# A hybrid decoder layer on eight cores: more places for token tiles and output buffers, and another split of the last MLP block

### What is the reference?

```python
def _layer(x, ...):                       # D_MODEL 2048, prompt 4 x 2048 tokens, 128 sample tokens
    h = _rmsnorm(x, norm_pre_mix)         # x * rsqrt(mean(x^2) + eps) * w
    proj = h @ w_in                       # q, k, v, gate, a, b, u
    conv = sum(conv_w[j] * xp[:, j:j + L] for j in range(4))
    qkv = jax.nn.silu(conv)               # then l2norm of q and k
    o_a, s_new = core(q, k, v, g, beta, s0)      # delta rule: chunks (prompt) or tokens (sample)
    o_a = _rmsnorm(o_a, norm_gdn_out) * jax.nn.silu(gate)
    o_b = pooled(u) @ w_pool * pool_scale # trailing windows 2/4/8/16
    mix = concat([o_a, o_b]) @ w_out
    x = x + _rmsnorm(mix, norm_post_mix)
    hm = _rmsnorm(x, norm_pre_mlp)
    ff = square(relu(hm @ w_up)) @ w_down # 8192 wide
    return x + _rmsnorm(ff, norm_post_mlp), ...
```

### What does the change do?

Norm: nine tiles have a place from the start (before, three), and their loads are all issued on ScalarE's queue at once; tiles 9 to 15 follow as places come free. GpSimd multiplies a tile by the norm weight right after the square, and VectorE multiplies by the root, read from PSUM. SiLU is one ScalarE operation for the first 48 blocks (before, 24). The `fo` buffers are eight. A lane begins only after all sixteen tiles are scaled. Seven of the eight out units stay in SBUF between the first and the later token blocks; one is loaded again. The residual goes through five buffers, and x1 is written to `y_main` itself. At the end the tokens are split 384, 384, 272; the third part of group 6 is put off and done with that of group 7 in one PSUM group of 16 matmuls; the first two parts are added to `y_main` by an accumulating DMA, the third on VectorE.

```diff
+EBLK = ((0, 384), (384, 384), (768, 272))
-            s.update(silu=(len(fb) < 24), c0=c0, n=n, ...
+            s.update(silu=(len(fb) < 48), c0=c0, n=n, ...
...
+    def both():
+        for n4 in range(4):
+            for j in range(4):
+                x = group(dws[7][n4], st="down", i=len(down))
+                down.append(dict(bank=x["idx"], unit=dws[7][n4], G=7, f=n4 * 4 + j, j=j, b=2, new=False, both=dws[6][n4], part=EBLK))
...
+        if G < 6:
+            downs(G, (0, 1, 2), "units")
+        elif G == 6:
+            downs(G, (0, 1), "units", EBLK)
         else:
+            downs(G, (0, 1), "tokens", EBLK)
+    both()
...
+    chain = [(wo[4], "lane", 4), (wo[5], "lane", 5), (wo[6], "lane", 6), (wo[7], wo3, 0), (wo[3], wo[7], 0), (u0, "squares", 7), (u0 + 1, wo[0], 1), (u0 + 2, wo[1], 2),
+             (u0 + 3, wo[2], 3), (u0 + 4, wo[3], 0), (u0 + 5, u0 + 1, 1), (u0 + 6, u0 + 2, 2), (u0 + 7, u0 + 3, 3)]
+    for i, a_, b_ in chain + [(len(units) - 4 + q, "up", 8 + q) for q in range(4)]:
+        units[i]["after"], units[i]["buf"] = a_, b_
...
         if not at.get("SG%d" % hh):
             return False
-        if fk < (24, 48)[hh]:
+        if nx["sc"] < 16 or fk < (24, 48)[hh]:
             return False
...
-        xpb = [arena1[:, q * 2048:(q + 1) * 2048].rearrange("p (k t) -> p k t", k=16) for q in range(3)]
+        xb = [arena1[:, q * 2304:(q + 1) * 2304] for q in range(5)] + [a2f[:, q * 2048:(q + 1) * 2048] for q in range(4)]
+        XB = {0: 0, 1: 1, 2: 2, 3: 5, 4: 6, 5: 7, 6: 8, 7: 3, 8: 4, 9: 0, 10: 1, 11: 2, 12: 3, 13: 4, 14: 0, 15: 1}
+        fo += [wpl[:, q, :, :].rearrange("p c d -> p (c d)")[:, 0:352] for q in range(4)]
...
 # VectorE
             def norm_sc(i):
                 w = NW(i)
+                bk = nbank(i)
+                e.wait_ge(n_gx, i + 1)
+                e.wait_ge(n_bc, i + 1)
+                dst = hTp[:, :, 3 + 128 * i:131 + 128 * i] if i < 8 else hTm[:, :, 15 + 128 * (i - 8):15 + 128 * (i - 8) + w]
+                ins = e.tensor_tensor(out=dst, in0=xv(i), in1=bk[:, 128:128 + w].unsqueeze(1).to_broadcast([128, 16, w]), op=ALU.mult)
                 ins.then_inc(n_h, 1)
...
 # ScalarE, ahead of its loop
+            for i in range(9):
+                e.dma_start(out=xv(i), in_=(xp_d.ap()[i] if i < 8 else xm_d.ap()[0])).then_inc(n_x[XB[i]], 16)
...
 # GpSimd
+                elif it[0] == "N" and it[2] == "sq":
                     i = it[1]
+                    e.wait_ge(n_sq, i + 1)
+                    e.tensor_tensor(out=xv(i), in0=xv(i), in1=pvec[:, PV_PREMIX:PV_PREMIX + 16].unsqueeze(2).to_broadcast([128, 16, NW(i)]),
+                                    op=ALU.mult).then_inc(n_gx, 1)
...
+            for b in H2:
+                c0, n = EBLK[b]
+                for p in range(4):
+                    e.wait_ge(y_st, 4 * b + p + 1)
+                    e.dma_start(out=y_main.ap()[:, 4 * p:4 * p + 4, c0:c0 + n], in_=ffa[:, 4 * p:4 * p + 4, c0:c0 + n], accum_op=ALU.add).then_inc(y_oa, 16)
...
 # SyncE, the residual
+                    if q == 3:
+                        e.wait_ge(o_ss, 1)
+                    if q >= NXR:
+                        e.wait_ge(z_ad, q - NXR + 1)
+                    e.dma_start(out=xrs[q % NXR][:, 0:2 * n].rearrange("p (f t) -> p f t", f=2),
+                                in_=xr_d.ap()[:, 2 * p:2 * p + 2, c0:c0 + n]).then_inc(z_x[q % NXR], 16)
...
 # VectorE, the end
             end_ms(2)
             for p in range(4):
                 end_piece(2, p)
+                end_add(p)
```

More of the change, by code:

```diff
@@ L219, in tables @@
     block(None, "sp", 1, 0, 0, 0)
-    wo = [unit("in" if n8 < 4 else "out", base["out"] + n8) for n8 in range(8)]
-    for n8 in range(8):
+    wo = {}
+    for n8 in (3, 0, 1, 2, 4, 5, 6, 7):
+        wo[n8] = unit("in", base["out"] + n8)
+    for n8 in wo:
         for j in H2:
@@ L275, in group @@
         return b
-    wo[0:4] = [unit("out", base["out"] + n8) for n8 in range(4)]
+    wo3, wo[3] = wo[3], unit("out", base["out"] + 3)
     for n8, j, b in ([(n8, j, b) for n8 in range(4, 8) for b in (1, 2) for j in H2] + [(n8, j, b) for b in (1, 2) for n8 in range(4) for j in H2]):
@@ L290, in ups, with downs @@
             up.append(dict(bank=x["idx"], unit=ws[u4], G=G, fc=u4 * 2 + j, j=j, b=b, new=(j == 0 and b == 0)))
[L292 to L295, removed]
-        else:
[L297 to L306, removed]
+    dws = []
+    def downs(G, blks, order, part=BLK):
+        for n4, j, b in [(n4, j, b) for b in blks for n4 in range(4) for j in range(4)] if order == "tokens" else [
+                (n4, j, b) for n4 in range(4) for j in range(4) for b in blks]:
+            w = dws[G][n4]
+            x = group(w, st="down", i=len(down))
+            down.append(dict(bank=x["idx"], unit=w, G=G, f=n4 * 4 + j, j=j, b=b, new=(j == 0 and b == 0), both=None, part=part))
+    def both():
[3 more added lines that the diff above has]
+                down.append(dict(bank=x["idx"], unit=dws[7][n4], G=7, f=n4 * 4 + j, j=j, b=2, new=False, both=dws[6][n4], part=EBLK))
+    ups(0)
+    for G in range(8):
+        if G < 7:
+            ups(G + 1)
+        dws.append([unit("down", G * 4 + n4) for n4 in range(4)])
+        if G < 6:
+            downs(G, (0, 1, 2), "units")
+        elif G == 6:
+            downs(G, (0, 1), "units", EBLK)
+        else:
+            downs(G, (0, 1), "tokens", EBLK)
+    both()
     seq = lane_items()
@@ L483, in schedule @@
              (sn + 4, 0): ["plr"], (rl + 2, 0): ["dl"], (os_ + 2, 0): ["finA"], (os_ + 4, 0): ["fin"], (u3 + 4, 0): ["pl012"], (t0 + 1, 0): ["ssl", "pl3"]}
-    land = {0: 9.4, 1: 12.7, 2: 21.3}
+    land = dict(enumerate((9.4, 12.7, 21.3, 33.0, 42.0, 50.0, 56.0, 62.0, 68.0)))
     STEPS = ("sq", "ss", "dg", "bc", "sc")
@@ L503, in nready @@
         r = nt[BEFORE[st], i]
[L504 to L511, removed]
-                return None
+        if st == "ss" and i >= 2:
+            if ("sc", i - 2) not in nt:
+                return None
+            r = max(r, nt["sc", i - 2])
+        if st == "sc":
+            r = max(r, nt["gx", i])
         return r + HOP
@@ L527, in nplace @@
             t += 0.4
[L528 to L532, removed]
-        else:
[L534 to L540, removed]
+            nt[st, i] = t
+        else:
+            nt[st, i] = run("d", max(t, nt["bc", i], nt["gx", i]), 2.35, True)
+            j = {0: 9, 1: 10, 2: 11, 7: 12, 8: 13, 9: 14, 10: 15}.get(i)
+            if j:
+                land[j] = max(nt[st, i], land[j - 1]) + 7.0
             if i < 8:
@@ L692, in build_program @@
             FIRST.setdefault(s["unit"], s["k"])
-    ENDS = {u["endf"]: i for i, u in enumerate(UNITS) if u["kind"] == "in"}
+    WO = {s["ch"] // 2: s["unit"] for s in FB if s["kind"] == "o"}
+    ENDS = {UNITS[u["after"]]["endf"]: i for i, u in enumerate(UNITS) if i <= WO[7] and u["after"] not in (None, "lane")}
+    LANE0 = ORDER.index(("L", 0, 15, "OT")) + 12
     with ExitStack() as st:
@@ L842, in build_program @@
         o_ss = sem("o_ss")
-        z_x = [sem("z_x%d" % q) for q in range(3)]
+        z_x = [sem("z_x%d" % q) for q in range(5)]
         z_ms, z_rs, z_st, z_ad, z_sq, z_ss, z_h, z_y, z_y0 = (sem(x) for x in ("z_ms", "z_rs", "z_st", "z_ad", "z_sq", "z_ss", "z_h", "z_y", "z_y0"))
-        y_x = [sem("y_x%d" % q) for q in range(6)]
-        y_sq, y_on, y_st, y_adv, y_adp, y_o = (sem(x) for x in ("y_sq", "y_on", "y_st", "y_adv", "y_adp", "y_o"))
+        y_x = [sem("y_x%d" % q) for q in range(4)]
+        y_ms, y_rs, y_sq, y_on, y_st, y_ad, y_o, y_oa = (sem(x) for x in ("y_ms", "y_rs", "y_sq", "y_on", "y_st", "y_ad", "y_o", "y_oa"))
         NPOOL = 17
+        ELAG = 3
+        EMS, EPC = (None, 5, 3), (None, (6, 8, 10, 12), (4, 5, 6, 7))
         MS, MH = (0, 2, 3), (1, 4, 5)
-        OPL, UPL = (0, 3, 7, 8), (8, 8, 10, 12)
         OI = {(s["f"], s["b"]): i for i, s in enumerate(OUT)}
@@ L875, in blk, with eblk, weights @@
             return t[:, f, c0:c0 + n]
+        def eblk(t, f, b):
+            c0, n = EBLK[b]
+            return t[:, f, c0:c0 + n]
+        def weights(i):
+            u = UNITS[i]
+            return wall[u["buf"]], w_d[u["buf"]], 16 * u["use"]
         def osq(f, b):
@@ L903, in fo_need @@
         def fo_need(p, k):
-            n = sum(1 for i, kk in enumerate(CV) if kk <= k and i % 4 == p)
+            n = sum(1 for i, kk in enumerate(CV) if kk <= k and i % 8 == p)
             return 16 * n
@@ L1173, in ff @@
                     e.wait_ge(sm, c)
[L1174 to L1177, removed]
+                c0, n = s.get("part", BLK)[s["b"]]
+                steps = [(wt, src, kc) for kc in range(kn)]
+                if s.get("both") is not None:
+                    steps = [(weights(s["both"])[0], upT[0], kc) for kc in range(kn)] + steps
+                for x, (w_, r_, kc) in enumerate(steps):
```

(114 more changed lines are left out.)

192 lines of the change are left out of this document (78 added, 114 removed).

### Where does the old version spend its time?

One profiled execution on the slowest core, in us unless ns is written; L12 is line 12 of the kernel. 1 busy time (PEld: TensorE's weight loads), 2 busy tenths in 40 slices (PEclk: granted clock), 3 DMA queues, 4 the chain that ended last, 5 costly groups with the idle time before them and its releaser, 6 DMA issues.

```text
span 2096.4 us, 41970 instructions; the slowest of 8 cores (2066.3 to 2096.4 us)
## 1 busy us (share of the span) xinstructions
PE 1832.6 (87%) x14420; PEld 1235.7 (59%) x14420; DVE 1045.5 (50%) x2036; ACT 655.5 (31%) x1435; POOL 629.2 (30%) x686
## 2 busy tenths in 40 slices
PE   3857688889888898869896999999999999999984
PEld 2535456657555576636563666666666666666652
DVE  4748658875677666653143324141423233231467
ACT  2524356666455554435332210101010110101031
POOL 2525345555454765413314011111102020100012
PEclk9889789999999999879898999999999999999997
DMA  9386423333243433435577836354554555443646
GB/s 204 107 157 126 78 50 73 65 76 62 54 81 74 86 86 81 101 51 89 125 155 166 165 70 140 67 126 91 103 100 95 107 101 99 76 88 75 149 101 165
DMA packets 157386, 212.98 MB, mean 102 GB/s; under 512 B 50016, under 2 KB 141408, under 8 KB 141792
## 3 DMA queue, kind: packets, MB, share of 16 engines
q0 software_dynamic: 16160, 109.65, 30.5%
q1 hardware_dynamic: 141024, 100.65, 18.7%
HBM read 282.95 MB, written 38.27 MB: 153 GB/s over the span
## 4 chain that ended last, share of the span: by engine, by line
PE 68%; DVE 9%; DMA 8%; issue 6%; ACT 4%; POOL 3%; SPq 1%; DVEq 0%; ACTq 0%; POOLq 0%
PE pb L1176 43%; PE pb L1037 13%; DMA arena<-xr 3%; DMA sc_kT<-arena 2%; DVE arena L1323 2%; PE pb L1140 2%; DMA sc_vT<-arena 1%; DVE arena L1635 1%; PE pb L1138 1%; PE pb L1142 1%; DMA arena<-xp 1%; PE pb L1071 1%; POOL arena L2047 1%; DVE arena L1366 1%; PE pb L1016 1%
## 5 line engine op out<-in xcount | busy, mean ns | idle before, releaser
L1176 PE MATMUL pb<-hT,wbuf 128*128 128x347 bf16 (+1 forms) x3584 | 544.2, 314 | 6.0 <-DVE hT L1584 4.5
L1176 PE MATMUL pb<-arena,wbuf 128*128 128x347 bf16 (+1 forms) x3072 | 468.0, 313 | 0.0
L1176 PEld LDWEIGHTS pb<-hT,wbuf 128*128 128x128 bf16 x3584 | 353.6, 99 | 190.4 <-issue 6.9
L1176 PEld LDWEIGHTS pb<-arena,wbuf 128*128 128x128 bf16 x3072 | 300.2, 98 | 155.6
L1037 PE MATMUL pb<-arena,wbuf 128*128 128x350 bf16 (+5 forms) x1920 | 341.7, 320 | 27.4 <-DVE arena L1323 19.8
L1876 ACT ACTIVATE arena<-pb 128x347 bf16<-128x347 f32 (+1 forms) x192 | 88.1, 459 | 698.9 <-PE pb L1176 698.9
L1611 DVE TENSOR_TENSOR arena<-arena,pb 128x347 f32<-128x347 f32 (+1 forms) x336 | 172.3, 516 | 207.1 <-PE pb L1176 207.1
L1037 PEld LDWEIGHTS pb<-arena,wbuf 128*128 128x128 bf16 x1920 | 178.1, 100 | 120.1 <-issue 41.5
L1599 DVE TENSOR_TENSOR arena<-arena 128x347 bf16<-128x347 bf16 (+1 forms) x192 | 68.5, 363 | 354.2 <-ACT arena L1876 354.2
L1323 DVE SCALAR_TENSOR_TENSOR arena<-pb,pvh,arena 128x347 f32<-128x347 f32 (+3 forms) x288 | 164.1, 570 | 84.0 <-ACT arena L1738 67.6
L1037 PE MATMUL pb<-hT,wbuf 128*128 128x344 bf16 (+2 forms) x1024 | 173.0, 324 | 12.6 <-DVE arena L1323 10.9
(11 more groups left out here) (255 smaller groups left out, 2148.3 us busy)
## 6 DMA issues: line engine op xcount, KB each, us to landing
wbuf<-w_units POOLq DMA_DIRECT2D x72, 1024.0 KB, 9.7
wbuf<-w_dunits POOLq DMA_DIRECT2D x32, 1024.0 KB, 8.5
arena<-xp SPq DMA_DIRECT2D x8, 1024.0 KB, 12.9
arena<-xm SPq DMA_DIRECT2D x8, 1024.0 KB, 12.0
hT<-st_gdn SPq DMA_DIRECT2D x16, 512.0 KB, 4.5
arena<-st_gdn SPq DMA_DIRECT2D x16, 512.0 KB, 5.3
o_gdn_s<-arena SPq DMA_DIRECT2D x16, 512.0 KB, 3.6
arena<-xr SPq DMA_DIRECT2D x16, 347.0 KB, 8.8
```

The source lines that it names most:

```text
L1176: ins = e.matmul(out=pb[b["pb"]][:, 0:n], lhsT=wbuf[s["unit"] % 4][:, kc * cols + s["j"] * 128:kc * cols + (s["j"] + 1) * 128], rhs=src[:, ...
```

### How long did it take before?

| what | value |
| --- | --- |
| time, median of 3 | 2082.34 us |
| the profiled execution: its own time, its span | 2097.98 us, 2096.4 us |
| busy PE / DVE / ACT / POOL | 1832.6 / 1045.5 / 655.5 / 629.2 us |
| PE busy in 0 to 25, 25 to 50, 50 to 75, 75 to 100 us | 3.19, 13.99, 16.40, 24.40 us |
| PE busy in 900 to 920, 920 to 940, 980 to 1000 us | 16.09, 8.19, 13.68 us |
| PE busy in 1090 to 1110, 1130 to 1150 us | 19.10, 11.47 us |
| PE busy in 1200 to 1800 us (three times 200) | 200.00, 200.00, 200.00 us |
| PE busy in 2020 to 2040, 2040 to 2060, 2060 to 2080 us | 15.18, 17.69, 6.87 us |

### Faster or slower?

Run time went down by 1.3%.

The kernel takes 2057.2 us (median of 4 executions) against 2082.11 us: a ratio of 0.9874 with a 95% interval of 0.9855 to 0.9893, or 25 us less. The profiled execution took 2055.93 us. That of before took 2097.98 us, 15.6 us over its median, so differences between the two traces can be too large by that much.

A forecast was written before the change was run, and what follows sets the result against it. The prediction took TensorE to set the time, busy for 1832.6 of 2096.4 us, so only its idle time and the tail could be won. Gains of 12 + 14 + 9 = 35 us gave 2047 us, range 2022 to 2072 us.

The forecast's parts named there:

- sum of 35 us: Whole kernel: gains of 12 us at the start, 14 in the middle and 9 at the end, giving 2047 us.
- Start: 100 to 150 us: TensorE's idle time mostly covered, part eaten by the head-group chain, SiLU helping a little; net about 12 us.
- eight buffers and tiles fetched ahead cover most of the 21.8 us idle: 100 to 150 us: TensorE idles as blocks wait for four output buffers; eight and early token tiles cover most of 21.8 us.
- to eat part: Serial head-group chain until about 1000 us, begun only after sixteen tiles are normalised: takes part of the start's gain, unsized.
- three fewer weight loads: Between output projection and MLP: with five residual buffers and no store between residual loads, should return about 14 us.
- Middle: Between output projection and MLP: residual loads of 12.9 and 15.3 us on the chain; about 14 us returned.
- End: Last token part: shorter scaling and doubled matmul groups, against four additions now on VectorE; 9 us gained.
- these shrink by 22%: At the end: the last token part's scalings of 6.1 and 6.6 us shrink by 22% with 272 columns, not 346.
- I take 9 us: At the end: gain taken for narrower scaling and doubled matmul groups, against four additions on VectorE; 9 us.
- The strongest way to the other side: Near 1000 us: later head-group start delays the chain by 40 us, cancelling gains, about 2087 us; chance of slower 0.07.

### Why was the prediction right in sign and range, and wrong in where the time came from?

The prediction was 2047 us, 35 us less, in a range of 2022 to 2072 us; measured are 2057.2 us, 25 us less. The main cause of the gain lies behind the head-group stage: from the first of the later output-projection matmuls to its end the kernel takes 1054.9 us against 1090.8 us before (median core). Doing the third token part of down group 6 in group 6 again costs 9.8 us (2063.57 us), and three residual buffers with the stores between the loads cost 9.2 us (ratio 0.9918, not 0.9874). The stages ahead of the output projection gave nothing and cost some 8 us. What held the gain at 25 us is the three out units loaded too early: with these loads put off by 57 us, the same kernel takes 2036.86 us. That the sum of 35 us came so near is in part luck: 12 us forecast for the start did not come, and the end brought 15 us more than was taken for it.

- **Start, 12 us forecast, none kept.** The step was "eight buffers and tiles fetched ahead cover most of the 21.8 us idle". TensorE's idle time from 100 to 150 us did fall by 13 us, but block 48 comes at 219.6 us, against 224.2 in the trace of before and 217.6 in the kernel before with nothing but the later lane start. The wait had moved: the load of the sample tokens held SyncE's queue for 26.9 us, and the eight stores behind it were issued only from 147 us on, so that all eight buffers were taken. On another queue the same load landed in 33.9 us and held ScalarE instead. In the kernel before it stood at 215 us and landed in 7.3 us; the tiles fetched ahead moved it to 119.5 us, among four weight loads of 1 MB. Fetched near 75 us into a place of its own, when the DMA engines are busy for 7% of the time (70 to 90 us), it brought block 48 forward by 8.9 us.
- **The head-group stage, forecast "to eat part".** It ate all, but not by the mechanism named. The later start of the lanes costs nothing: put into the kernel before, this rule alone gives a ratio of 0.9994. Against that kernel the changed one leads by 8.6 us at block 112 and 10.2 us at block 152, and trails by 6.0 us at block 160 and 7.9 us at the output projection. The 16 us are lost where the out units are prefetched: three loads of 1 MB beside another weight load, and a sample-state load of 512 KB that takes 23.1 us on the chain. TensorE's order is fixed, so one late operand stops both lanes and the projections. In the forecast "three fewer weight loads" stood on the side of the gains; when the kept ones are loaded was not asked.
- **Middle, 14 us forecast, 12 us in the traces.** From the first of the later output-projection matmuls to the first down block it takes 226.2 us against 238.5. Mechanism right: the residual loads left the chain, and with three buffers and the old stores 9.2 us of time (5.9 us of this stretch) are gone again. The rest, with the three fewer weight loads, was not tried alone. It is not more because VectorE took the loads' place: TensorE's largest wait there is now 15.7 us for VectorE's `hT` scaling, and near 1110 to 1130 us it is busy for 4.4 of 20 us. With the pieces there in time, GpSimd adds them one behind the other while VectorE scales, and the two get in each other's way (next point).
- **End, 9 us forecast, 24 us in the traces.** From the first down block to the last matmul it takes 809.5 us against 823.5, and behind it 19.2 us against 29.6; the kernel before with the later lane start has 823.5 and 29.8 us too. With group 6's third part not put off these are 814.3 and 23.0 us, so 9 us of the 24 come from the deferral. The step that failed was "these shrink by 22%" and "I take 9 us": it scaled VectorE's operation by its columns (272 against 346 is 21% less). The mean of the last part's scaling fell by 45%, from 897 to 496 ns. The rows of the last 110 us, the kernel before:

```profile
L1635 DVE SCALAR_TENSOR_TENSOR arena<-arena,pvec_sb,brsT 128x347 f32<-128x347 f32 x32 | 24.9, 839 | 0.8 <-ACT brsT L1848 0.8
L1635 DVE SCALAR_TENSOR_TENSOR arena<-arena,pvec_sb,brsT 128x346 f32<-128x346 f32 x16 | 13.2, 897 | 1.3 <-ACT brsT L1848 1.3
```

and the kernel after (line, engine, operation, tiles, forms, count | busy us, mean ns of one | idle before):

```profile
L1662 DVE SCALAR_TENSOR_TENSOR arena<-arena,pvec_sb,brsT 128x384 f32<-128x384 f32 x32 | 17.6, 611 | 0.3 <-ACT brsT L1914 0.3
L1662 DVE SCALAR_TENSOR_TENSOR arena<-arena,pvec_sb,brsT 128x272 f32<-128x272 f32 x16 | 6.9, 496 | 1.1 <-ACT brsT L1914 1.1
```

Wider operations became quicker: 384 columns in 611 ns against 347 in 839. Busy time fell from 38.1 to 24.5 us for the same 1040 columns. Before, the operations that overlap a GpSimd addition are the long ones (last section); in the changed kernel these additions had gone to the DMA engines and to VectorE itself. How much of the 15 us beside the deferral is this, and how much the narrower last part, was not tried apart.

- **The strongest way to the other side** was a delayed head-group chain with a cost of 40 us. The lanes' start did not cost anything; the delay that came was 16 us within eight blocks, from the early weight loads, and without it the kernel is 18.7 us faster. So the risk was rightly placed before the output projection, with the wrong cause.

The trace of before puts the changed kernel 37 us ahead at block 112 and 22 us at block 144. The 15 us between are not lost time: the kernel before with the later lane start shows the same (28 and 12 us), which fits its order: it has nine fewer lane steps ahead of block 112 than the old one, and six more ahead of block 144. What stays open is where the trace of before lost the 11 us by which it comes later to the output projection than that kernel, as the two take the same time.

### What carries over to other kernels?

A prefetch into a free place is not free: look at which small load shares the DMA engines with it, and whether an engine with a fixed order waits for that load; here three loads of 1 MB put off by 57 us were worth 18.7 us. A small load can also be moved into such company by a change that never names it, as the sample tokens were here. Before calling a lead a gain, count what else each order has done by that point. When many buffers fill all the same, look for the queue behind them that stands still, and then at what the load itself waits for, not only at the queue. Before scaling a VectorE duration by its columns, compare its mean with its minimum: here a mean of 839 ns over a minimum of 566 showed that another engine was in its way, and taking that one away was worth more than the columns.

### What did the runs show of the hardware?

VectorE's scaling with two SBUF tensors in takes 0.57 us when GpSimd does no tensor addition, and far longer beside one. Over the eight cores of the kernel before, the 320 such operations of the end that overlap no GpSimd addition average 0.572 us (at most 0.583); the 64 that do average 2.29 us. The slowest core's row has the same spread (duration ns, least, median, most):

```profile
L1635 DVE SCALAR_TENSOR_TENSOR arena<-arena,pvec_sb,brsT x48: 566/573/3179, 2021.3 to 2088.2; 128x347 f32<-128x347 f32 x32, 128x346 f32<-128x346 f32 x16
```

and its timeline shows one addition of 3.0 us inside a run of 8 scalings that takes 6.6 us and not 4.6 (8 x 0.573):

```profile
2082.13 6.61 DVE L1635 SCALAR_TENSOR_TENSOR arena<-arena,pvec_sb,brsT 128x346 f32<-128x346 f32 x8
2084.37 3.01 POOL L2076 TENSOR_TENSOR arena<-arena,hT 128x1384 f32<-128x1384 f32 x1 [5.22 <-DVE arena L1635]
```

The Trainium skill, "GPSIMD Engine Reference", section "Specifications", has GpSimd's SBUF interfaces as shared with VectorE, with contention for VectorE instructions that have two SBUF inputs. The traces agree, and put it at 2.29 against 0.57 us. In the changed kernel's middle the same holds for the first scaling (1.27 us beside an addition, 0.57 without), with single ones of up to 6.6 us. How much it costs depends on the company: in the middle of the kernel before, where GpSimd waits for residual pieces between its additions, those beside one average 0.82 us.

A small load in short runs can wait far longer than its size says, and the company matters more than the runs. The sample tokens are 128 KB in runs of 64 bytes, on SyncE's queue in both kernels. Before, issued at 215 us beside one weight load of 1 MB, they landed in 7.3 us (5.5 to 7.3 over the cores); in the changed kernel, issued at 119.5 us among four, in 31.4 us (29.3 to 32.5 over the cores), where the four weight loads took 14.5 us (median). In runs of 1 KB, with the DMA engines nearly idle, the same 128 KB landed in 2.1 us. The three kernels in this order (issue, count, KB, median us to landing):

```profile
arena<-xt SPq DMA_DIRECT2D x1, 128.0 KB, 7.3
arena<-xt SPq DMA_DIRECT2D x1, 128.0 KB, 31.4
sacc<-xt ACTq DMA_DIRECT2D x1, 128.0 KB, 2.1
```

The Trainium skill, "DMA: Bandwidth & Descriptors", section "Specifications", asks for transfers of at least 512 B for line rate. The traces agree in direction (2.1 against 7.3 us, though the company differs there too); the step from 7.3 to 31.4 us is at the same runs.
